# Exchanging the rotary halves in VectorE's read of psum instead of by a permutation matmul

**Trace summary.** How to read it: one execution, slowest core, us unless ns; L and a number is a source line. 1 busy time by engine, 2 the same in 40 slices (tenths; PEclk the granted TensorE clock), 3 DMA queues, 4 the chain that set the end, 5 groups by cost and what they waited for, 6 DMA issues and landing times.

```text
span 2676.1 us, 63539 instructions; the slowest of 8 cores (2648.1 to 2676.1 us)
## 1 busy us (share of the span) xinstructions
PE 2563.9 (96%) x22838; PEld 1886.5 (70%) x22838; DVE 1497.4 (56%) x2622; ACT 1234.1 (46%) x2244; POOL 617.0 (23%) x462
## 2 busy tenths in 40 slices
PE   6999999999999999999998899899999999999996
PEld 4666677777777777777777565688888888844442
DVE  4557556786665444656788512577676776710004
ACT  4547565444446555565445444544444444421211
POOL 0002332322000000333330275711111111133223
PEclk8879999999999999999999999999999999999998
DMA  9746433433222222233442944275444443356554
GB/s 253 237 122 153 106 91 87 112 101 71 44 62 68 51 44 60 64 87 94 112 104 44 312 162 142 86 231 176 157 147 150 146 158 143 123 194 201 168 193 145
DMA packets 102211, 347.87 MB, mean 130 GB/s; under 512 B 12064, under 2 KB 32400, under 8 KB 87056
## 3 DMA queue, kind: packets, MB, share of 16 engines
q1 hardware_dynamic: 93552, 314.41, 37.0%
q0 software_dynamic: 8352, 29.40, 6.9%
HBM read 346.91 MB, written 26.25 MB: 139 GB/s over the span
## 4 chain that ended last, share of the span: by engine, by line
PE 86%; DMA 5%; DVE 3%; issue 2%; ACT 2%; POOL 0%; SPq 0%; DVEq 0%; ACTq 0%; POOLq 0%
PE ps L1182 23%; PE ps L829 18%; PE ps L838 14%; PE ps L1198 10%; PE ps L1109 4%; PE ps L995 4%; PE ps L965 4%; PE ps L851 2%; PE ps L1207 1%; PE ps L1002 1%; DMA sb_wv<-wh 1%; PE ps L1089 1%; DVE sb_h L1802 1%; PE ps L1071 1%; DMA sb_xp<-xr 1%
## 5 line engine op out<-in xcount | busy, mean ns | idle before, releaser
L1595 DVE TENSOR_TENSOR sb_dacc<-sb_P,sb_dacc 128x516 f32<-128x516 bf16 x576 | 446.5, 775 | 203.9 <-ACT sb_P L1280 150.4
L829 PE MATMUL ps<-sb_x,sb_wk 128*128 128x512 bf16 x1920 | 467.7, 384 | 12.4 <-DVE sb_cs L1482 5.2
L838 PE MATMUL ps<-sb_wv,sb_x 128*128 128x128 bf16 x7168 | 450.4, 219 | 11.9 <-DMA sb_wv<-wh 5.5
L838 PEld LDWEIGHTS ps<-sb_wv,sb_x 128*128 128x128 bf16 x7168 | 424.5, 98 | 27.2 <-issue 14.9
L829 PEld LDWEIGHTS ps<-sb_x,sb_wk 128*128 128x128 bf16 x1920 | 187.3, 98 | 193.8 <-issue 34.5
L1435 ACT ACTIVATE sb_y<-sb_t,sb_convb,sb_convw 128x512 f32<-128x512 f32 x176 | 143.3, 814 | 360.4 <-DVE sb_t L1771 359.7
L1198 PE MATMUL ps<-sb_aT,sb_wd 128*128 128x512 bf16 x1232 | 266.1, 379 | 0.0
L1279 ACT ACTIVATE sb_P<-ps,sb_fb,sb_rS 128x258 bf16<-128x258 f32 x320 | 181.2, 566 | 181.5 <-PE ps L965 149.7
L995 PE MATMUL ps<-sb_P,sb_VV 128*128 128x258 bf16 (+1 forms) x1280 | 244.1, 273 | 8.0 <-DVE sb_P L1577 4.3
L965 PE MATMUL ps<-sb_q,sb_kT 128*128 128x258 bf16 (+1 forms) x1280 | 245.4, 270 | 4.7 <-ACT sb_P L1273 2.3
L1273 ACT ACTIVATE sb_P<-ps 128x516 bf16<-128x516 f32 x264 | 156.6, 602 | 153.6 <-PE ps L965 118.2
(11 more groups left out here) (191 smaller groups left out, 3723.1 us busy)
## 6 DMA issues: line engine op xcount, KB each, us to landing
sb_ws<-wup SPq DMA_DIRECT2D x88, 1024.0 KB, 6.0
sb_ws<-wdn SPq DMA_DIRECT2D x64, 704.0 KB, 8.0
sb_xp<-xr SPq DMA_DIRECT2D x64, 512.0 KB, 8.7
sb_cs<-csk_d SPq DMA_DIRECT2D x64, 512.0 KB, 3.6
sb_ws<-wo SPq DMA_DIRECT2D x16, 1024.0 KB, 6.6
sb_m<-mask_d SPq DMA_DIRECT2D x42, 258.0 KB, 3.8
sb_cs<-csq_d SPq DMA_DIRECT2D x32, 258.0 KB, 3.1
sb_hT<-xh SPq DMA_DIRECT2D x4, 2064.0 KB, 31.9
```

The costliest lines, as they stand in the source:

```text
L829: ins = pe.matmul(ps[:, BANK[i], 0:n], lhsT=w[:, kc, :], rhs=src[:, kc, c0:c0 + n], start=(kc == 0), stop=(kc == KC - 1))
L838: ins = pe.matmul(ps[:, BANK[i], 128 * t:128 * t + 128], lhsT=src[:, kc, c0:c0 + 128], rhs=wvv[:, kc, :], start=(kc == 0), stop=(kc == KC ...
L1595: dve.tensor_tensor(out=dacc[:], in0=P[:], in1=dacc[:], op=ALU.add).then_inc(s_da, 1)
```

**Old kernel.**

| what | value |
|---|---|
| time, median of 3 runs | 2661.97 us (2661.55 to 2670.55) |
| profiled execution: its own time / span of its slowest core | 2677.17 us / 2676.1 us |
| PE (TensorE) busy | 2563.9 us, 96% |
| DVE (VectorE) busy | 1497.4 us, 56% |
| ACT (ScalarE) busy | 1234.1 us, 46% |
| POOL (GpSimd) busy | 617.0 us, 23% |
| chain that ended last | PE 86%, DMA 5%, DVE 3%, issue 2%, ACT 2% |
| permutation matmuls (L819) | 96 |
| product with the sine table (L1482) | 96, 57.4 us |

**Reference program.**

```python
def rope(x, pos):
    half = HEAD_DIM // 2                      # 64
    ...
    cos, sin = jnp.cos(ang), jnp.sin(ang)
    xf = x.astype(jnp.float32)
    x1, x2 = xf[..., :half], xf[..., half:]
    out = jnp.concatenate([x1 * cos - x2 * sin, x2 * cos + x1 * sin], axis=-1)
    return out.astype(x.dtype)

def reference(x, mem, ...):
    ...
        qa = rope(split_heads(qa, N_MOBA_HEADS), pos)
        ka = rope(split_heads(ka, N_MOBA_HEADS), pos)
        o_moba = moba_attention(qa, ka, va)
    ...
```

**Change tried.** The permutation matrix, its load and its 96 matmuls go. VectorE reads the projection itself from psum, in two products of 64 partitions each: partitions 64 to 127 of psum go with the sine rows 0 to 63 into rows 0 to 63, and the other way round. It waits for ScalarE's copy (`s_kbf`) where it waited for the permutation (`s_perm`). ScalarE no longer waits for the permutation before it writes the next copy. The place of the product in VectorE's order stays as it was.

```diff
-    def pe_perm(R):
-        n = rope_n(R)
-        i = UNO[RUNITS[R]]
-        pe.wait_ge(s_kbf, R + 1)
-        pe.matmul(ps[:, BANK[i], 0:n], lhsT=rperm[:], rhs=kbf[R % 2][:, 0:n], start=True, stop=True).then_inc(s_perm, 1)
...
-            mid = lo + 1 if kind == 'V' else lo + 4
             if kind == 'V':
-                pe_vtiles(h, idx, lo, mid)
+                pe_vtiles(h, idx, lo, hi)
             else:
-                pe_rows(h, kind, idx, lo, mid)
-            if pr is not None:
-                pe_perm(pr)
-            if kind == 'V' and mid < hi:
-                pe_vtiles(h, idx, mid, hi)
-            elif mid < hi:
-                pe_rows(h, kind, idx, mid, hi)
+                pe_rows(h, kind, idx, lo, hi)
...
             if R >= 2:
-                act.wait_ge(s_perm, R - 1)
                 act.wait_ge(s_cos, R - 1)
             act.activation(out=kbf[R % 2][:, 0:n], in_=ps[:, BANK[i], 0:n], func=AF.Copy).then_inc(s_kbf, 1)
...
-        dve.wait_ge(s_perm, R + 1)
+        dve.wait_ge(s_kbf, R + 1)
         dve.wait_ge(s_cs[R % 2], 16 * (R // 2 + 1))
-        dve.tensor_tensor(out=c[:, n:2 * n], in0=ps[:, BANK[i], 0:n], in1=c[:, n:2 * n], op=ALU.mult).then_inc(s_rot, 1)
+        dve.tensor_tensor(out=c[0:64, n:2 * n], in0=ps[64:128, BANK[i], 0:n], in1=c[0:64, n:2 * n], op=ALU.mult)
+        dve.tensor_tensor(out=c[64:128, n:2 * n], in0=ps[0:64, BANK[i], 0:n], in1=c[64:128, n:2 * n], op=ALU.mult).then_inc(s_rot, 1)
```

More of the change, by code:

```diff
@@ L125 @@
     UNITS += [u for u in PRO.get(_n, []) if u[1] in 'KQ']
-WORK, RUNITS, PERM_AT, T_AT = {}, [], {}, {}
+WORK, RUNITS, ROT_AT, T_AT = {}, [], {}, {}
 _pend = None
@@ L139 @@
                 pr, _pend = _pend, None
-                PERM_AT[pr] = n
+                ROT_AT[pr] = n
             WORK.setdefault(n, []).append((h, kind, idx, lo, lo + w, pr))
@@ L246, in build_program @@
     pastb_d = din("pastbias", [128, 144]); past01_d = din("past01", [128, 144], BF16); own01_d = din("own01", [128, 144], BF16)
-    identf_d = din("identf", [128, 128]); identb_d = din("identb", [128, 128], BF16); rperm_d = din("rperm", [128, 128], BF16); onesb_d = din("onesb", [128, 128], BF16)
+    identf_d = din("identf", [128, 128]); identb_d = din("identb", [128, 128], BF16); onesb_d = din("onesb", [128, 128], BF16)
     onesf_d = din("onesf", [128, 128]); triext_d = din("triext", [128, 130], BF16); hm_d = din("hm", [128, 4], BF16)
@@ L284, in build_program @@
     s_zb, s_ze, s_sp, s_cum, s_Tb, s_E, s_Es, s_C = (sem(n) for n in ("zb", "zexp", "softplus", "cum_psum", "totals", "E_psum", "E", "C"))
-    s_unit, s_kbf, s_perm, s_cos, s_rot, s_rope, s_V = (sem(n) for n in ("unit", "kbf", "perm", "cos_part", "sin_part", "roped", "V"))
+    s_unit, s_kbf, s_cos, s_rot, s_rope, s_V = (sem(n) for n in ("unit", "kbf", "cos_part", "sin_part", "roped", "V"))
     s_ksumb, s_gm, s_m8, s_ge, s_maskv, s_mT, s_fb = (sem(n) for n in ("ksumb", "gate", "top8", "chosen", "maskv", "maskT", "fox_bias"))
@@ L311, in over @@
         return place(name, shape, dt, off)[0]
-    identb = new("identb", [128, 128], BF16); onesb = new("onesb", [128, 128], BF16); rperm = new("rperm", [128, 128], BF16)
+    identb = new("identb", [128, 128], BF16); onesb = new("onesb", [128, 128], BF16);
     triext = new("triext", [128, 130], BF16); hm = new("hm", [128, 4], BF16); halov = new("halov", [128, 1], F32)
@@ L583, in sp_before @@
         for t_, d_ in [(trif, trif_d), (order4, order_d), (onesf, onesf_d), (kbias, kbias_d.rearrange("p (a b) -> p a b", a=4)),
-                       (identb, identb_d), (rperm, rperm_d), (triext, triext_d), (hm, hm_d), (halov, halov_d)]:
+                       (identb, identb_d), (triext, triext_d), (hm, hm_d), (halov, halov_d)]:
             sp.dma_start(out=t_[:], in_=d_).then_inc(s_const, 16)
@@ L620, in sp_heads @@
                 for R in range(2, len(RUNITS)):
-                    if PERM_AT[R - 2] + 1 == n and R not in (RLATE, RLATE + 1):
+                    if ROT_AT[R - 2] + 1 == n and R not in (RLATE, RLATE + 1):
                         sp_cs(R)
@@ L916, in pe_mem, with pe_piece @@
         ins.then_inc(s_unit, 1)
-    def pe_piece(h, kind, idx, lo, hi, pr):
+    def pe_piece(h, kind, idx, lo, hi):
         if kind in 'KQV':
@@ L1012, in pe_before @@
                 if kind == 'C':
-                    pe.wait_ge(s_const, 16 * 9)
+                    pe.wait_ge(s_const, 16 * 8)
                     pe.wait_ge(s_sp, 1)
@@ L1053, in pe_heads @@
                 for item in WORK.get(n, []):
-                    pe_piece(*item)
+                    pe_piece(*item[:5])
                 if n >= 2 and (n - 2) % NM in ENDS:
@@ L1667, in dve_before @@
             if n == NT + 3:
-                dve.wait_ge(s_const, 16 * 9)
+                dve.wait_ge(s_const, 16 * 8)
                 dve.wait_ge(s_E, 1)
@@ L1695, in dve_heads @@
                 for R in range(len(RUNITS)):
-                    if PERM_AT[R] + 2 == n:
+                    if ROT_AT[R] + 2 == n:
                         dve_ksum(R)
@@ L1887 @@
     x = f(x); mem = f(mem)
-    rp = np.zeros((128, 128), np.float32)
-    for m_ in range(128):
-        rp[(m_ + 64) % 128, m_] = 1.0
     tri = (np.arange(128)[:, None] <= np.arange(128)[None, :]).astype(np.float32)
@@ L1915 @@
         "bfr": np.ascontiguousarray(np.tile(f(b_f).reshape(1, 8), (128, 1))),
-        "identf": np.eye(128, dtype=np.float32), "identb": np.eye(128, dtype=np.float32).astype(NPBF), "rperm": rp.astype(NPBF), "onesb": np.ones((128, 128), NPBF),
+        "identf": np.eye(128, dtype=np.float32), "identb": np.eye(128, dtype=np.float32).astype(NPBF), "onesb": np.ones((128, 128), NPBF),
         "onesf": np.ones((128, 128), np.float32), "trif": tri,
```

**After the run.** Change in run time: +0.62%.

The kernel became slower: 2677.86 and 2679.29 us, against 2661.55 to 2670.55 us before; the ratio is 1.0062, 95% interval 1.0034 to 1.0091. Executions in which a die ran at a visibly lower clock are left out of every ratio here.

The account below looks back on a forecast made before the run. The prediction took TensorE to bound the kernel in the attention heads. Removed matmuls, -17.3 us, plus longer TensorE waits, +4 us, gave -13 us: 2648 us, range 2640 to 2661.

Parts of the forecast that it names:

- 96 matmuls leave TensorE's unbroken stream and save 17.3 us: Attention heads, TensorE: removing 64 matmuls of 512 columns and 32 of 258 saves 17.3 us on the path setting the end.
- Each half product lasts as long as a whole one, so VectorE gets 57 to 65 us more: VectorE, attention heads: each 64-partition product lasts like a whole one, 679 ns median, adding about 57 to 65 us.
- This is mostly hidden, since VectorE has a quarter of its time free, and TensorE's waits grow by 4 us: Attention heads: VectorE's free time mostly hides its added work; TensorE's waits for psum banks, 10.4 us, grow by about 4.
- In 40 of 96 cases the product starts earlier, because it no longer waits for the matmul, and ends when it did; in the others it ends some 0.6 us later: VectorE's rotary product: 40 waits for the permutation, 46.3 us, vanish; the other 56 products end some 0.6 us later.
- The strongest way to a slower kernel: Masked heads: VectorE, 70% busy, falls behind; most of 56 late products hold TensorE 0.5 us each, 28 us, about 2673 us.

**Why the prediction was wrong.**

The main cause of the slowdown is the second product on VectorE, in the MoBA heads, where VectorE also masks. With one product over all 128 partitions and no matmul (the exchange of the halves left out) the kernel took 0.9963 of the time before; with the matmul kept and two products it took 1.0095; with both parts of the change 1.0062. So the second product costs 1.0062 - 0.9963, about 1.0% or 26 us, and the missing matmuls give back 0.4%. Keys and queries are rotated beside six MoBA and four FoX heads. In the changed kernel these six MoBA heads took 534.2 us instead of 508.6, the four FoX heads 344.0 instead of 348.8. With the change made only beside FoX heads the kernel took 0.9978.

- *96 matmuls leave TensorE's unbroken stream and save 17.3 us.* The direction was right and the size too large: with the matmuls gone and one product on VectorE the kernel gained 0.37%, 10 us (0.16 to 0.58% by its interval), and its heads took 12.3 us less. The stream was not unbroken: between 260 and 1560 us TensorE's waits summed to 39.3 us on core 0 before and to 47.4 in that run (cores 2, 3 and 6: 38.4 to 40.9 and 41.4 to 47.1), so part of the saved time was waited instead. No run prices a single matmul.
- *Each half product lasts as long as a whole one, so VectorE gets 57 to 65 us more.* Right: 693 and 683 ns for a half with 512 elements a partition, 678 for the whole; the two lines were busy for 115.3 us where one had been busy for 57.4. The Trainium skill, page "VectorE: DVE Perf Modes", section "Why `tensor_reduce` can't reduce along partition axis", says that the engine streams along the free dimension with an independent lane for each partition; by that, half the partitions take no less time, and the trace agrees.
- *This is mostly hidden, since VectorE has a quarter of its time free, and TensorE's waits grow by 4 us.* This step failed. The free time was an average over a stretch of 250 us, 70% busy. In a MoBA head VectorE was busy for 70.5 of 89.0 us before, 79%, and 79.7 of 94.9 after, and part of the rest is 0.17 us pauses between a mask and its sum, which no other work filled. The kernel gives it its work in one order, so the extra 0.7 us reaches whatever stands behind it. TensorE's waits on core 0 grew by 22.6 us for the psum banks that the products free (5.2 to 27.8) and by 10.7 us for masked tiles (4.3 to 15.0): 33 us where 4 were counted. Other waits shrank, for ScalarE's copies of the values (15.1 to 9.1) and for weights (5.8 to 1.9); all together grew by 26 us (39.3 to 65.4, from 260 to 1560 us). VectorE's load also grew by more than the products: 41 of 231 masks instead of 21 began while GpSimd was executing, and the masks took 11.6 us longer.
- *In 40 of 96 cases the product starts earlier, because it no longer waits for the matmul, and ends when it did; in the others it ends some 0.6 us later.* VectorE's wait did fall, from 47.0 to 8.2 us. But 23.3 of the 47.0 us lay in FoX heads, where there was slack (VectorE busy for 51.9 of 88.6 us in one of them). In the MoBA heads the products came later: on core 0, counted from the end of ScalarE's copy, the 56 whose copy ended in a MoBA head started after 1.82 us on average before and after 2.35 us in the changed kernel, and ended after 2.39 and 3.51 us. At the start of one head TensorE stood still for 3.30 us until the second half was done, where it had waited 0.95 us.
- *The strongest way to a slower kernel: VectorE falls behind in the masked heads and 56 late products hold TensorE for 0.5 us each, about 2673 us; slower by over 0.5% at a chance of 8%.* This is what happened, at 2678 us. The mechanism was named. That its price came near was in part luck: TensorE waited for the product 24 times, 1.2 us on average, and the 10.7 us more for masked tiles were not in it. The error was to weigh it by the mean share of busy time.

How the lateness splits is not settled. With both products moved ahead of the mask and the sum, the kernel took 0.9995 of the time before, so that order gives back two thirds of what the second product costs (1.0062 to 0.9995, where one product had 0.9963). But in it the masks also ran 25.4 us shorter, as 4 of them met GpSimd instead of 41. With the products reading ScalarE's copy, so that the copy frees the bank (the exchange left out), TensorE did not wait for the products, its waits for masks grew to 21.1 us and the kernel took 1.0041; there the products themselves took 148.4 us instead of 115.3. Shown is that the second product costs in these heads. What the late bank, the late masks and the masks that meet GpSimd cost one by one stays open.

**What to carry to other kernels.**

Price work that moves to a second engine in the stage where that engine has least slack, not by its mean share: with the matmuls gone, the second product cost the four FoX heads 1.5 us (342.5 to 344.0) and the six MoBA heads 33.5 us (500.7 to 534.2). Where stages differ, make the exchange only where there is slack (0.9978 here). Try to put first in an engine's order what frees another engine's buffer (0.9995 for 1.0062 here, with shorter masks as a second reason). Halving the partitions of an instruction did not shorten it (693 and 683 ns for the halves, 678 for the whole); count its elements per partition.

**What the runs showed of the hardware.**

TensorE's clock fell after a long wait. In the changed kernel, the stretch of the 3.30 us wait at the start of a head, and the stretch right behind it (length, then PE, PEld, DVE, ACT, POOL busy, clock), and two groups of 32 matmuls (start, length):

```profile
1297.80:1301.10 3.30, 0.10 (x1) 0.00 (x0) 3.05 (x8) 1.05 (x3) 0.70 (x2) 1.00 0.84 176
1301.10:1304.40 3.30, 3.20 (x33) 3.23 (x34) 2.18 (x4) 0.00 (x0) 2.76 (x2) 0.58 0.71 150
```

```profile
1301.20 3.23 PE L832 MATMUL ps<-sb_wv,sb_x 128*128 128x128 bf16 x32 [3.30 <-DVE sb_cs L1469]
...
1305.50 1.95 PE L832 MATMUL ps<-sb_wv,sb_x 128*128 128x128 bf16 x32
```

The granted clock behind the wait is 0.58, that is mostly the lower level of 1.2 GHz. The 32 matmuls there took 3.23 us, and the next 32 of the same kind, at a granted clock of 1.00 again, 1.95. By these two the wait cost some 1.3 us more than its own length, an estimate, and no line of waits shows that part. Before, the wait at this place was 0.95 us, and the granted clock behind it stayed at 1.00.

A VectorE product with two SBUF inputs waited for GpSimd. With the products reading ScalarE's copy from SBUF (start, length):

```profile
1312.65 1.17 POOL L718 TENSOR_TENSOR sb_cs<-sb_kbf,sb_cs 128x512 f32<-128x512 bf16 x1 [4.89 <-ACT sb_kbf L1225]
1312.68 1.68 DVE L1469 TENSOR_TENSOR sb_cs<-sb_kbf,sb_cs 64x512 f32<-64x512 bf16 x1 [0.44 <-ACT sb_kbf L1225]
1314.37 0.69 DVE L1470 TENSOR_TENSOR sb_cs<-sb_kbf,sb_cs 64x512 f32<-64x512 bf16 x1
```

GpSimd began 0.03 us earlier and ended at 1313.82. The first product took 1.68 us and ended 0.54 us after that; its twin, with GpSimd idle, took 0.69. The Trainium skill, page "SBUF — State Buffer", section "SBUF: two separate sides", says that a VectorE instruction with two SBUF inputs and a GpSimd instruction that reads SBUF exclude each other for a whole instruction; by that, VectorE waits until GpSimd is done, and this trace agrees, as the product ended only behind GpSimd's instruction. Read from psum, the same product took 605 ns on average instead of 929. The masks too read two tiles in SBUF: in the changed kernel the 41 that began while GpSimd was executing lasted 1091 ns on average, the other 190 lasted 423.

Reading psum across the partition halves cost VectorE nothing. A half that read partitions 64 to 127 for rows 0 to 63, or the other way round, took 693 and 683 ns in the median; with the matmul kept and each half reading its own partitions, the halves took 682 and 694.
